# The routing table's arithmetic moved behind an expert's first weight splits, and one split moved ahead of the bias work

## What was changed

In the first pass over the experts, VectorE calls `table()` behind the `w_lo` of expert 0's chunk 3, not ahead of the first bias sums; and it makes the `w_lo` of chunk 2 ahead of the split of `b1` (`bias_low`), not behind `xe_lo`. No operation is added or taken away.

```diff
                     if e == 1:
-                        table()
                         constants(0)
                     slot_scalars(e, base + e)
                 if first:
                     constants(2)
+                    low_of(dve, EXPERT_SLOT[2], LEAD + 3, (LEAD + 2) % SPLITS)
                     bias_low()
                 select(0, 0)
                 for j in range(EARLY * first, 4):
...
                             dve.wait_ge(b1_lo_done, 2)
                         x_part(base, 0, 0)
                         x_part(base, 0, 1, HT)
-                        if first:
-                            low_of(dve, EXPERT_SLOT[2], LEAD + 3, (LEAD + 2) % SPLITS)
                     low_of(dve, EXPERT_SLOT[j], base * PER_EXPERT + (c + 1), c % SPLITS)
+                if first:
+                    table()
                 low(0, base)
```

## The program it belongs to

```python
def moe_ffn(u, w_router, b_router, w1, b1, w2, b2):
    logits = (xt @ w_router + b_router).astype(jnp.float32)
    top_val, top_idx = lax.top_k(logits, TOP_K)
    gate = jax.nn.softmax(top_val, axis=-1)
    ...
    def expert_block(args):
        xb, e = args
        hid = clamped_swiglu(xb @ w1[e] + b1[e])
        return hid @ w2[e] + b2[e]
    ys = lax.map(expert_block, (xs, blk_expert)).reshape(P, d)
    ys = ys * row_gate[:, None].astype(ys.dtype)
    out = jax.ops.segment_sum(ys, row_tok, num_segments=T + 1)[:T]
```

## Baseline

| | |
|---|---|
| time, median of 3 | 1454.95 us (1454.31 to 1455.92) |
| profiled execution, its own time | 1454.95 us |
| its span | 1452.9 us |
| TensorE matmul busy | 1398.9 us, 96% of the span |
| VectorE busy | 1199.9 us, 83% |
| ScalarE busy | 995.1 us, 68% |
| GpSimd busy | 179.1 us, 12% |
| chain that ended last | TensorE 92%, ScalarE 3%, VectorE 3% |
| `w_lo` of a chunk on VectorE (L613) | 2289 ns, x384 |
| `w_hi` of a chunk on ScalarE (L604) | 1916 ns, x384 |
| the table's first and second operation on VectorE | begin at 279.55 and 280.26 us |
| its third, 0.17 us | begins at 280.99 us |

### One profiled run, no edit

How to read it: one execution, slowest core, us unless ns; L and a number is a source line. 1 busy time by engine, 2 the same in 40 slices (tenths; PEclk the granted TensorE clock), 3 DMA queues, 4 the chain that set the end, 5 groups by cost and what they waited for, 6 DMA issues and landing times.

```text
span 1452.9 us, 19652 instructions
## 1 busy us (share of the span) xinstructions
PE 1398.9 (96%) x6638; PEld 1151.0 (79%) x6638; DVE 1199.9 (83%) x1025; ACT 995.1 (68%) x935; POOL 179.1 (12%) x116
## 2 busy tenths in 40 slices
PE   5999898799999999999999999999999999999995
PEld 3778786688888888888888888888888888888884
DVE  5476354889998999999988999999899988999886
ACT  5335634267777777777777777777777777777773
POOL 0000120261111111111111111111111111111001
PEclk9999998599999999999999999999999999999998
DMA  7311314599999999999999999999999999999953
GB/s 306 118 58 59 110 58 148 171 361 406 407 404 379 388 380 386 383 384 381 383 386 381 380 382 379 386 384 385 377 383 387 376 379 389 376 385 383 387 182 136
DMA packets 74853, 467.63 MB, mean 322 GB/s; under 512 B 9765, under 2 KB 11854, under 8 KB 24126
## 3 DMA queue, kind: packets, MB, share of 16 engines
q1 hardware_dynamic: 65198, 434.01, 75.9%
q0 software_dynamic: 9616, 33.13, 8.6%
HBM read 443.73 MB, written 23.38 MB: 322 GB/s over the span
## 4 chain that ended last, share of the span: by engine, by line
PE 92%; ACT 3%; DVE 3%; DMA 1%; issue 1%; POOL 0%; SPq 0%; DVEq 0%; ACTq 0%
PE psum L1056 24%; PE psum L1057 24%; PE psum L1062 24%; PE psum L1071 2%; PE psum L1092 2%; PE psum L1100 2%; PE psum L1828 2%; PE psum L1830 2%; PE psum L1829 2%; PE psum L1818 1%; PE psum L1820 1%; PE psum L1819 1%; PE psum L1941 1%; PE psum L1915 1%; DMA b_raw<-b 1%
## 5 line engine op out<-in xcount | busy, mean ns | idle before, releaser
L613 DVE TENSOR_TENSOR w_lo<-ring,w_hi 128x2048 fp32r<-128x2048 f32 x384 | 876.3, 2289 | 114.3 <-ACT w_hi L604 113.9
L604 ACT ACTIVATE w_hi<-ring 128x2048 fp32r<-128x2048 f32 x384 | 735.7, 1916 | 144.0 <-PE psum L1062 144.0
L1056 PE MATMUL psum<-w_hi,xe_hi 128*128 128x512 f32 x1024 | 407.1, 398 | 2.7 <-issue 2.7
L1057 PE MATMUL psum<-w_hi,xe_lo 128*128 128x512 f32 x1024 | 401.3, 392 | 0.0
L1062 PE MATMUL psum<-w_lo,xe_hi 128*128 128x512 f32 x1024 | 275.1, 390 | 0.2 <-DVE w_lo L613 0.2
L1056 PEld LDWEIGHTS psum<-w_hi,xe_hi 128*128 128x128 f32 x1024 | 192.8, 188 | 43.8 <-issue 3.0
L1062 PEld LDWEIGHTS psum<-w_lo,xe_hi 128*128 128x128 f32 x1024 | 192.2, 188 | 41.9 <-DVE w_lo L613 0.6
L1057 PEld LDWEIGHTS psum<-w_hi,xe_lo 128*128 128x128 f32 x1024 | 193.0, 188 | 40.3
L1056 PE MATMUL psum<-w_hi,hid_hi 128*128 128x512 f32 x512 | 205.7, 402 | 1.4 <-DVE hid_lo L897 1.4
L1057 PE MATMUL psum<-w_hi,hid_lo 128*128 128x512 f32 x512 | 200.0, 391 | 0.0
L692 POOL DMA_INDIRECT acc_dram<-y_sb,slot_tab x31 | 57.4, 1850 | 953.1 <-ACT y_sb L778 953.1
(11 more groups left out here) (270 smaller groups left out, 1299.1 us busy)
## 6 DMA issues: line engine op xcount, KB each, us to landing
ring<-stream SPq DMA_DIRECT2D x399, 1024.0 KB, 7.7
acc_dram<-h SPq DMA_DIRECT2D x5, 512.0 KB, 9.9
h<-x SPq DMA_DIRECT2D x1, 2048.0 KB, 7.7
u_dram<-u SPq DMA_DIRECT2D x4, 512.0 KB, 5.7
fin<-acc_dram SPq DMA_DIRECT2D x4, 512.0 KB, 6.6
y<-fin SPq DMA_DIRECT2D x4, 512.0 KB, 2.6
bias_flipped<-band_dram SPq DMA_DIRECT2D x1, 1024.0 KB
b_raw<-b SPq DMA_DIRECT2D x4, 256.0 KB, 7.2
```

Source lines behind the costliest of these rows:

```text
L604: nc.scalar.activation(w_hi[parts][:, :], ring[ringslot][:, :], ACT.Copy).then_inc(hi_done, 1)
L613: nc.vector.tensor_tensor(w_lo[parts][:, :], ring[ringslot][:, :], w_hi[parts][:, :].bitcast(F32), ALU.subtract).then_inc(lo_done, 1)
L1056: MM(outs[n], xh[:, k0 + i, :], wh[:, i, cols], start=(first and i == 0), stop=False)
L1057: MM(outs[n], xl[:, k0 + i, :], wh[:, i, cols], start=False, stop=False)
```

## Forecast, written ahead of the run

The prediction took VectorE as the last link where the change acts, with TensorE near full from there to the end. Its terms, 2.0 + 8.8 + 1.2 = 12.0 us, gave 1467 us, range 1459 to 1474.

## Timing with the edit

New time over old: 1.0068, so slower.

| | before | after |
|---|---|---|
| time, median | 1454.93 us (1451.65 to 1458.73, 6 runs) | 1464.81 us (1462.47 to 1466.21, 6 runs) |
| ratio | | 1.0068, 95% interval 1.0052 to 1.0086 |
| span of the profiled execution | 1452.9 us | 1461.1 us |
| TensorE matmul busy | 1398.9 us | 1397.6 us |

The kernel became slower by about 9.9 us. TensorE did the same work (1398.9 and 1397.6 us busy); it stood idle longer.

What follows compares the result with a forecast made beforehand.

Steps and rivals of the forecast that it cites:

- The start of the products: At TensorE's first expert product: the early `w_lo` ahead of `xe_lo` in VectorE's queue makes products start about 2.0 us later.
- The table made near 301.6 us: On VectorE, the table's arithmetic now comes behind a `w_lo` ending near 300.0, so it is made near 301.6, not 281.2.
- the stores out every 2.44 us: On GpSimd while VectorE is full: 16 indirect stores, one every 2.44 us, take 39.0 us, to 340.6.
- ScalarE's wait: At the scaling of expert 0's output, wanted at 342.5: ScalarE stands for the table, there near 352.4; 8.8 us taken.
- The forecast's own sum: For ScalarE's stand at expert 0's scaling: about 9.9 us, before allowing for quick early stores, which made it 8.8.
- TensorE runs dry and stands nearly as long.: During ScalarE's stand at expert 0's scaling: ScalarE makes every `w_hi`, so TensorE stands nearly as long as its 8.8 us.
- Gather and half clock: Behind the pause: expert 2's gather, issued only behind the table, and some half-clock products add about 1.2 us more.
- A delay is not won back: From TensorE's first expert product to the end: TensorE is near full, so a delay stays in the total time.

## Afterwards

### Why the prediction was right

The time went the way that was forecast, by 9.9 us where 12 were said, and lies inside the range of 1459 to 1474 us. The mechanism was the one named. Several of its sizes were off, in opposite directions, and that the total came so close is partly luck. **The main cause is the late routing table.** With the table's arithmetic alone put back in its old place, the changed kernel took 1457.03 us (ratio 1.0019 to the kernel before); with only the early `w_lo` put back, it took 1462.63 us (1.0056). In the changed kernel ScalarE waited 9.34 us for the table before it could scale expert 0's output, and TensorE then stood 5.37 us.

Step by step:

- **The start of the products, forecast 2.0 us later.** Right: measured 1.8 us against a fixed mark ahead of the change. The `w_lo` of 2.29 us stands in VectorE's queue ahead of the `xe_lo` that TensorE's first product needs, and the table's 1.6 us, taken away ahead of it, gave little back, as the bias sums wait for TensorE's own products: with the table back at its old place and the early `w_lo` left in, the start is 2.2 us late, so 0.4 was given back where 0.2 was said. That kernel's ratio was 1.0003 to 1.0035.
- **The table made near 301.6 us, the stores out every 2.44 us.** Right on both: it was made at 300.85, and the 16 stores took 40.8 us, 2.55 each.
- **ScalarE's wait, forecast 8.8 us.** The size is right, 9.34 us, but by errors that cancel. The stores ended 1.9 us later than said (342.50, not 340.6) and their landing took 5.7, not 5.1; the wait for the table's load behind it was 3.2 us and not 6.1. The forecast's own sum gave 9.9, from which 1.1 was taken off in case the early stores were quick. The train was slower than its sum, so that reason did not hold.
- **"TensorE runs dry and stands nearly as long."** This step was mis-sized, the largest miss: TensorE stood 5.37 us and not 8.8. ScalarE works ahead of TensorE. In the trace before, the `w_hi` that ScalarE made behind the scaling was ready at 343.57 us and TensorE took it up at 347.56, so it lay there 4.0 us. Of the 9.34 us the first 4.0 used up that lead; 9.34 less 4.0 is the 5.3 that TensorE felt.
- **Gather and half clock, forecast 1.2 us together.** The sum was low, and one part of it void. The gather for expert 2 cost nothing here: issued at 352.01, it was there when TensorE came to it at 359.21. The clock cost 2.0 us: granted 0.59 behind the pause, the next chunk took 4.8 us and not 2.8.
- **A delay is not won back.** Right: one of TensorE's operations (L1100), from its next use behind the pause to its last, spans 1063.2 us in both traces, 362.2 to 1425.4 us before and 371.6 to 1434.8 after.

The terms as measured, 1.8 and 5.4 and 2.0, make 9.2 us of the 9.9 (interval of the ratio: 7.6 to 12.5 us). The first chunk of expert 0 also took 4.4 us and not 4.1, and the two chunks behind the slow one 6.9 and not 6.4. That makes 9.9; counted from the same mark, TensorE reached expert 2's first product 10.0 us later than before. The two profiled executions differ by only 8.2 us in span, as that of the changed kernel reached the mark 0.7 us earlier and spent 1.2 us less behind the last L1100.

The runs also showed what the forecast only assumed. The table is late because the stores go out slowly, and they do so because VectorE's `w_lo` holds GpSimd up. With 8 of the 16 stores left out the wait vanished (1455.57 us). With the 15 `w_lo` operations behind the table's arithmetic cut to one column each, all 16 stores took 0.98 to 1.08 us instead of 0.98 to 5.30, while the DMA stayed at 405 GB/s (400 without that edit); the train shrank from 40.8 to 20.4 us, the wait vanished, and the time was 1455.28 us. The page "SBUF — State Buffer" of the Trainium skill, section "Who interferes with whom", states that a VectorE instruction with two SBUF inputs contends with a GpSimd instruction that reads SBUF. The trace agrees: `w_lo` reads `ring` and `w_hi`, both in SBUF (the on-chip memory that the engines read), and 12 of the 13 stores that began beside one ended 0.85 to 0.91 us behind its end. Two that began beside operations with one input in PSUM (where TensorE puts its results) took 0.98 us, 0.1 less than if held in the same way. The same section infers that such a `tensor_tensor` leaves descriptor making alone. The direct load of the table fits that: it took 0.60 us both beside a running `w_lo` (before, at 322.62, with two `w_lo` from 321.16 to 325.65) and with VectorE idle (after, at 348.23). For these indirect stores the measurement says otherwise, and it decides. Which part of a store waits, such as the reading of its places from `table_at` in SBUF, no run here separates.

Being late is not what costs, but being later than the slack. With the arithmetic moved into VectorE's idle gap behind `xe_lo`, some 8 us earlier than in the changed kernel and still 12 us later than before, the kernel took 1457.04 us with no wait of ScalarE for the table: the same as with the table back at its old place (1457.03 us). It was close: the table was there at 343.07, and ScalarE used it from 343.64.

### What to carry to other kernels

Before moving a few short operations behind the "real" work, follow what they release to the first reader, with the durations of the busy stage it will then run in: here 1.6 us of arithmetic led a chain of 50 us, and the kernel before had 11.2 us of slack at its end (table there at 329.28, wanted at 340.52). A wait of a producer reaches the bottleneck only less the producer's lead, so read from the trace how long each item lies ready before it is used; then add what the clock takes back after a pause. And look for the second reader: with ScalarE's use of the late table taken out, the kernel got no faster (1467.97 us against 1464.81), as TensorE then stood 10.4 us for the next expert's tokens, whose gather needs the same table.

### What the runs showed of the hardware

- One of the table's indirect stores, issued by GpSimd, took 0.98 us with VectorE quiet, and up to 5.30 us while two `w_lo` ran back to back (322.52 to 327.00 us; the store, begun at 322.56, ended at 327.86). What counts is what VectorE runs when the store begins: a store that began 0.13 us ahead of a `w_lo` (330.81 and 330.94) took 0.98. With both inputs in SBUF even an operation of 0.69 us held a store (1.50 us, at 303.15 before the change). The delay lies in GpSimd's own instruction and not in the DMA queues, which moved 405 GB/s while all 16 stores took 0.98 to 1.08 us.
- After 5.4 us in which TensorE did nothing, its granted clock was 0.59 over the next 5.1 us: 0.50, its level of 1.2 GHz, over the first 3.8 of them, and 1.00, its level of 2.4 GHz, from 359.50 to 364.00. At the lower level matmuls of 512 columns came every 0.43 us and not every 0.23. The page "TensorE: Matmul & The Clock Gate" of the Trainium skill (Part 1) says that the throttled state is the default and activity releases it. The trace agrees: lower after the pause, and full again while TensorE worked without a gap.
- A stall may speed up what ends it, but this is not shown. In the changed kernel ScalarE stood, the DMA engines' share fell to 0.34 and the table's load was waited for 3.2 us; with ScalarE going on it was 5.6 at a share of 0.97. But in the kernel with only the early `w_lo` put back ScalarE stood as well, and the load was waited for 5.4 us at a share of 0.68.
